# A hybrid decoder layer on eight cores: x loaded behind weights, a root per row block, centring four units ahead, the decay's square on ScalarE

### What does this kernel compute?

```python
z = _rmsnorm(h, g_norm) @ w_in            # a_val, a_glu, a_gate, b_x, b_gate
v = a_val * sigmoid(a_glu)
v = causal_dwconv(v, 31 taps)             # per channel
v = silu(layernorm(v)) * silu(a_gate)
xb = causal_dwconv(b_x, 4 taps)
r, i = sigmoid(xb @ w_r + b_r), sigmoid(xb @ w_i + b_i)    # 8 heads of 128
log_a = -8 * r * softplus(-lam)
a = exp(log_a)
hs_t = a_t * hs_{t-1} + sqrt(1 - a_t**2) * (i * xb)_t
h = h + concat(v, hs * silu(b_gate)) @ w_out
h = h + (p @ w_pe) * sigmoid(h @ w_pg)
y = _rmsnorm(h, g_final)
```

### What does the change do?

1. SP waits for the cast of piece 4 before it loads x blocks 8 to 11, and for piece 5 before blocks 12 to 15. GpSimd casts pieces 6 and 7 after the roots of blocks 4 to 7.
2. Each row block has a root of its own. ScalarE's squares, VectorE's scalings and TensorE's turns of blocks 4 to 15 are spread over units 0 to 2; GpSimd scales none. lru(0) moves within unit 2, the first two tap matrices to unit 3.
3. ScalarE squares the decay right behind its Exp; square_a is gone from GpSimd.
4. In units with two convolution tiles and from unit 28 on, conv_half of the early tile comes before lru.
5. The last stats, its ScalarE and VectorE parts and lru(29) move behind the last b_gate tile. Units 28 and 29 (and not 30 and 31) use the glu's free buffers for tanh of b_gate.
6. center runs four tiles ahead of gated, not two.

```diff
+HALF_FIRST = [len(LATE_AT[u]) > 0 or u >= 28 for u in range(NU)]
     def thg_of(u):
-        return thg[u % 2] if u < NU - 2 else th[u % 2]
+        return th[u % 2] if u in (NU - 4, NU - 3) else thg[u % 2]
...
@@ tensor @@
-                if u == NU - 1:
-                    stats(NU - 1)
                 for j, (c, nt) in enumerate(A1_AT[u]):
...
-                    if u == 2:
-                        turn_x(12 + 2 * j)
-                        turn_x(13 + 2 * j)
-                        if j == 1:
-                            turn_xs()
+                if u < 3:
+                    turn_x(4 * u + 4)
+                    turn_x(4 * u + 5)
...
                 inproj(32 + u // 4, u % 4, ("bg", u), e_bg)
-                if u < 2:
-                    turn_x(4 * u + 4)
-                    turn_x(4 * u + 5)
+                if u == NU - 1:
+                    stats(NU - 1)
+                if u < 3:
+                    turn_x(4 * u + 6)
+                    turn_x(4 * u + 7)
+                if u == 2:
+                    turn_xs()
                 if BG_FIRST[u]:
                     gates(u)
-                if u < 2:
-                    turn_x(4 * u + 6)
-                    turn_x(4 * u + 7)
@@ scalar, gate_exp @@
+                act.wait_ge(a_a, u + 1)
+                act.activation(out=a2[u % 2][:], in_=aa[u % 2][:], func=AF.Square).then_inc(a_a2e, 1)
@@ scalar, tanh_bg @@
-                if u >= NU - 2:
+                if u in (NU - 4, NU - 3):
                     act.wait_ge(v_v, NU)
+                elif u >= NU - 2:
+                    act.wait_ge(v_mixB, u - 3)
@@ scalar, gate_sqrt @@
-                act.wait_ge(p_a2, u + 1)
+                act.wait_ge(a_a2e, u + 1)
@@ scalar, the loop @@
+                if u < 3:
+                    square_x(4 * u + 4)
+                    if u > 0:
+                        square_x(4 * u + 5)
                 for j, (c, nt) in enumerate(A1_AT[u]):
                     tanh_glu(c, nt)
                     if u < 4 and j == 0:
                         xb_bias(u)
-                    if u == 0:
-                        square_x(4 + 2 * j)
-                        square_x(5 + 2 * j)
-                    if u == 1 and j == 0:
-                        for k in range(8, 12):
-                            square_x(k)
+                    if u < 3 and j == 0:
+                        if u == 0:
+                            square_x(5)
+                        square_x(4 * u + 6)
+                        if u > 0:
+                            square_x(4 * u + 7)
+                if u == 0:
+                    square_x(7)
+                if u == 2:
+                    square_xs()
...
@@ vector, the loop @@
                 for j, (c, nt) in enumerate(A1_AT[u]):
                     glu(c, nt)
                     if u < 4 and j == 0:
                         xb_half(u)
+                    if u < 3:
+                        pre_row(4 * u + 4 + 2 * j)
+                        pre_row(4 * u + 5 + 2 * j)
+                if u < 3:
+                    uT_scale(4 * u + 4)
+                    uT_scale(4 * u + 5)
+                if u == 2:
+                    pre_row_s()
+                if HALF_FIRST[u]:
+                    for i_ in EARLY_AT[u]:
+                        conv_half(i_)
-                if u >= 2:
+                if 3 <= u < NU - 1:
                     lru(u - 2)
-                for i_ in EARLY_AT[u]:
-                    conv_half(i_)
+                if not HALF_FIRST[u]:
+                    for i_ in EARLY_AT[u]:
+                        conv_half(i_)
                 if not BG_FIRST[u]:
                     b_first(u)
+                if u == 2:
+                    lru(0)
                 bg_silu(u)
-                if u < 2:
-                    uT_scale(4 * u + 4)
-                    uT_scale(4 * u + 5)
+                if u < 3:
+                    uT_scale(4 * u + 6)
+                    uT_scale(4 * u + 7)
...
+                if u == NU - 1:
+                    dve.wait_ge(a_msq, 1)
+                    dve.tensor_tensor(out=m2_i[:], in0=psS[1][:], in1=m2_i[:], op=ALU.subtract).then_inc(v_var, 1)
+                    lru(NU - 3)
...
             lru(NU - 1)
+            center(2)
+            center(3)
...
             for n in range(4, NU + 4):
-                if n - 2 < NU:
-                    center(n - 2)
+                if n < NU:
+                    center(n)
                 gated(n - 4)
@@ gpsimd @@
-            load_wri(0)
-            for n in range(3, RING):
+            for n in range(3, 6):
                 cast(n)
             pool.wait_ge(d_id, 16)
             pool.wait_ge(d_c2, 32)
             diag_b(0)
+            load_wri(0)
+            for k in range(4, 8):
+                root_x(k)
+            for n in range(6, RING):
+                cast(n)
...
             load_wri(1)
             diag_b(1)
-            pre_rows(1)
-            pool.wait_ge(d_mask, 48)
-            taps(0)
-            taps(1)
             for u in range(NU):
+                if u == 3:
+                    pool.wait_ge(d_mask, 48)
+                    taps(0)
+                    taps(1)
...
-                square_a(u)
                 if u < 2:
-                    pre_rows(u + 2)
+                    for k in range(4 * u + 8, 4 * u + 12):
+                        root_x(k)
+                    if u == 1:
+                        root_x(16, NS)
@@ sync @@
             load_x(1)
+            sp.wait_ge(d_cast[4], 16)
             load_x(2)
+            sp.wait_ge(d_cast[5], 16)
             load_x(3)
```

More of the change, by code:

```diff
@@ L376, in build_nc @@
                                         "y", "smp", "stA2"))
-        p_zero, p_xn, p_T, p_dB, p_mul, p_smp, p_a2, p_rs, p_ry = (sem("p_" + n) for n in ("zero", "xn", "T", "dB", "mul", "smp", "a2", "rs", "ry"))
+        p_zero, p_T, p_dB, p_mul, p_smp, p_rs, p_ry = (sem("p_" + n) for n in ("zero", "T", "dB", "mul", "smp", "rs", "ry"))
         block = es.enter_context(nc.Block())
@@ L436, in turn_xs @@
                 ps = bank(("us",))
-                pe.wait_ge(v_xn, 3 * NT + 2)
+                pe.wait_ge(v_xn, 17)
                 for kc in range(8):
@@ L803, in _ @@
                     xb_bias(u)
-                if u == NU - 1:
-                    act.wait_ge(e_stat, NU)
-                    act.activation(out=mean_i[:], in_=psS[0][:], func=AF.Copy).then_inc(a_mean, 1)
-                    act.activation(out=m2_i[:], in_=psS[0][:], func=AF.Square).then_inc(a_msq, 1)
+                if u < 3:
+                    square_x(4 * u + 4)
+                    if u > 0:
+                        square_x(4 * u + 5)
                 for j, (c, nt) in enumerate(A1_AT[u]):
@@ L823, in _ @@
                 tanh_bg(u)
+                if u == NU - 1:
+                    act.wait_ge(e_stat, NU)
+                    act.activation(out=mean_i[:], in_=psS[0][:], func=AF.Copy).then_inc(a_mean, 1)
+                    act.activation(out=m2_i[:], in_=psS[0][:], func=AF.Square).then_inc(a_msq, 1)
                 if BG_FIRST[u]:
@@ L827, in _ @@
                     bx_copy(u + 1)
-                if u == 1:
-                    for k in range(12, 16):
-                        square_x(k)
-                    square_xs()
                 for i_ in LATE_AT[u]:
@@ L889, in pre_row @@
             def pre_row(k):
-                t, r = divmod(k, 4)
-                dve.wait_ge(p_rs, 2 * k + 2 if t == 0 else 2 * t + 8)
+                dve.wait_ge(p_rs, 2 * k + 2)
                 dve.wait_ge(d_x[k], 16)
-                if t >= 2:
+                if k >= 8:
                     dve.wait_ge(e_utr, k - 7)
@@ L897, in pre_row_s @@
             def pre_row_s():
-                dve.wait_ge(p_rs, 2 * NT + 8)
+                dve.wait_ge(p_rs, 34)
                 dve.wait_ge(d_xs, 16)
@@ L1042, in _ @@
                         xb_half(u)
-                    if u == 2:
-                        uT_scale(12 + 2 * j)
-                        uT_scale(13 + 2 * j)
-                        if j == 1:
-                            uT_scale_s()
-                if u < 2:
-                    for k in range(4 * u + 4, 4 * u + 7):
-                        pre_row(k)
-                if u >= 2:
+                    if u < 3:
[10 more added lines that the diff above has]
+                if 3 <= u < NU - 1:
                     lru(u - 2)
-                for i_ in EARLY_AT[u]:
-                    conv_half(i_)
+                if not HALF_FIRST[u]:
+                    for i_ in EARLY_AT[u]:
+                        conv_half(i_)
                 if not BG_FIRST[u]:
                     b_first(u)
+                if u == 2:
+                    lru(0)
                 bg_silu(u)
-                if u < 2:
-                    uT_scale(4 * u + 4)
-                    uT_scale(4 * u + 5)
+                if u < 3:
+                    uT_scale(4 * u + 6)
+                    uT_scale(4 * u + 7)
+                if u == 2:
```

(20 more changed lines are left out.)

32 lines of the change are left out of this document (2 added, 30 removed).

### What does the profiler show before the change?

The page is one execution under the profiler, slowest core; times in us unless marked ns, Lnnn a source line. Parts: engine busy times, 40 slices in busy tenths (PEclk is TensorE's granted clock), DMA queues, the critical chain, the costliest instruction groups (busy, mean ns, idle before and its releaser), DMA issues.

```text
span 778.8 us, 11566 instructions; the slowest of 8 cores (763.5 to 778.8 us)
## 1 busy us (share of the span) xinstructions
PE 667.1 (86%) x3384; PEld 301.1 (39%) x3384; DVE 459.1 (59%) x583; ACT 384.3 (49%) x559; POOL 245.2 (31%) x254
## 2 busy tenths in 40 slices
PE   7657579997997997989989787588899999999982
PEld 3223234443443443433434333233444444444430
DVE  3152463878586675785767868666633564454453
ACT  3323525565564663663666576355624345434341
POOL 3342202436244353353354331455515000000000
PEclk9678779999999998998999999899999999999997
DMA  8960003534536435345373645641292652123111
GB/s 205 213 155 1 0 1 97 98 88 88 103 123 123 136 83 136 80 96 124 92 162 78 157 102 162 192 124 53 62 238 91 164 158 83 59 84 105 58 55 58
DMA packets 52284, 83.47 MB, mean 107 GB/s; under 512 B 9760, under 2 KB 31136, under 8 KB 51504
## 3 DMA queue, kind: packets, MB, share of 16 engines
q1 hardware_dynamic: 42176, 62.95, 27.0%
q0 software_dynamic: 10048, 19.78, 15.4%
HBM read 81.10 MB, written 30.24 MB: 143 GB/s over the span
## 4 chain that ended last, share of the span: by engine, by line
PE 47%; DVE 20%; issue 13%; ACT 12%; DMA 5%; POOL 1%; DVEq 1%; ACTq 0%; SPq 0%; POOLq 0%
PE psg L542 15%; PE psg L453 15%; PE psg L565 7%; DVE xb L960 6%; PE psg L517 3%; DMA ring<-w_in 3%; DVE xb L954 3%; DVE mixB L968 2%; ACT L700 2%; ACT th L700 2%; PE psg L576 2%; ACT bxb L686 2%; PE psg L477 2%; DMA xrow<-x_p 2%; DVE cvh L937 1%
## 5 line engine op out<-in xcount | busy, mean ns | idle before, releaser
L453 PE MATMUL psg<-uT,ring 128*128 128x512 bf16 x1024 | 256.5, 404 | 31.7 <-DMA ring<-w_in 12.2
L453 PEld LDWEIGHTS psg<-uT,ring 128*128 128x128 bf16 x1024 | 102.2, 102 | 169.3 <-issue 69.3
L1168 POOL TENSOR_TENSOR T<-maskb,w_sb 128x1152 bf16<-128x1152 bf16 x32 | 70.7, 2212 | 116.0 <-PE psg L486 114.3
L517 PE MATMUL psg<-uT,ring 128*128 128x512 bf16 x256 | 60.5, 386 | 17.7 <-DVE cvN L983 10.3
L1175 POOL TENSOR_TENSOR asq<-aa 128x512 f32<-128x512 f32 x32 | 35.7, 1116 | 122.0 <-ACT aa L724 122.0
L686 ACT ACTIVATE bxb<-psg 128x512 bf16<-128x512 f32 x32 | 42.1, 1325 | 51.8 <-PE psg L453 51.8
L486 PE MATMUL psg<-vI,T 128*128 128x512 bf16 x288 | 67.5, 378 | 0.0
L565 PE MATMUL psg<-wpg_sb,h1T 128*128 128x512 bf16 (+1 forms) x272 | 61.5, 379 | 2.3 <-ACT h1T L778 2.3
L928 DVE SCALAR_TENSOR_TENSOR vch<-th,psg 128x512 bf16<-128x512 f32 x32 | 21.9, 684 | 70.2 <-ACT th L700 70.2
L542 PE MATMUL psg<-wo_sb,mixB 128*128 128x512 bf16 x256 | 60.5, 379 | 0.0
L542 PE MATMUL psg<-wo_sb,cvN 128*128 128x512 bf16 x240 | 57.0, 379 | 0.0
(11 more groups left out here) (173 smaller groups left out, 1060.0 us busy)
## 6 DMA issues: line engine op xcount, KB each, us to landing
ring<-w_in POOLq DMA_DIRECT2D x40, 256.0 KB, 6.0
xrow<-x_p SPq DMA_DIRECT2D x16, 512.0 KB, 20.1
cscr<-stage SPq DMA_DIRECT2D x32, 256.0 KB
cvN<-cscr SPq DMA_DIRECT2D x8, 1024.0 KB, 11.2
cvh<-x_p SPq DMA_DIRECT2D x16, 512.0 KB, 4.6
y_p<-cvh SPq DMA_DIRECT2D x16, 512.0 KB, 3.5
vscr<-vch SPq DMA_DIRECT2D x8, 512.0 KB, 2.8
vI<-vscr SPq DMA_DIRECT2D x32, 128.0 KB
```

Of the source, the lines that this page charges most:

```text
L453: i = pe.matmul(ps[:], lhsT=w[:, kc * 128:(kc + 1) * 128], rhs=uT[:, kc, nt * TN:(nt + 1) * TN], start=(kc == 0), stop=(kc == 7))
L517: i = pe.matmul(ps[:].rearrange("p (n q) -> p n q", q=128), lhsT=slot_of(32 + c)[:, kc * 128:(kc + 1) * 128], rhs=uT[:, kc, :].rearrange(" ...
L1168: pool.tensor_tensor(out=T[i_ % 2][:].rearrange("p a (b c) -> p (a b) c", c=32), in0=maskb[:].unsqueeze(1).to_broadcast([128, 36, 32]), in ...
```

### How fast was the old version?

| | |
|---|---|
| time, median of 3 runs | 774.93 us (774.38 to 813.93) |
| the profiled execution | 780.37 us |
| its span, core 7, the slowest | 778.8 us |
| the other cores' spans | 763.5 to 777.2 us |
| TensorE busy | 667.1 us (86%) |
| VectorE, ScalarE, GpSimd busy | 459.1 (59%), 384.3 (49%), 245.2 (31%) |

### What happened to the run time?

Change in run time: -3.4%.

The changed kernel takes 748.37 us (median of 4 runs; 774.83 for the kernel before beside it), a ratio of 0.9656, 95% interval 0.9601 to 0.9712. In a second comparison it was 748.86 against 775.33, 0.964 (0.9604 to 0.9675). So 26.5 us are gained where 40 were forecast. The medians count every run, also those in which one die ran at a lower granted clock (here one of 834.77 us), while the ratios leave those out. The profiled execution took 746.2 us, with spans of 737.9 to 744.6 us.

The account below looks back on a forecast made before the run. TensorE was taken to bound the kernel wherever it has work, leaving its holes: 16 + 3 + 18 + 3 = 40 us off 780.4, less 5.4 to the median, gives 735 us; forecast 727 to 742, range 717 to 757.

Parts of the forecast that it names:

- (a): Rival: only the start-up pays, as the chain from tanh through lru to Sqrt limits the loop; 755 us, chance 0.20.
- Start-up: Units 0 to 3: 10 + 5 + 4 - 0.6 - 2 = 16.4 us gained, taken as 16, bounds 11 to 21.
- Weights ahead of x: Start-up: holding eight row blocks of x lets unit 0's last weight piece land at about 35, not 45: 10 us gained.
- Roots per block: Start-up: scalings fall under the projections, gaining 5.0 us for unit 0 and 4.0 for unit 1.
- The Square: Loop: ScalarE's 0.7 us delay per unit hides in a unit pair's 1.6 us slack, costing 0; weight waits give 3 back.
- The 16-bit copy: Two-tile units 8, 12, 16, 20: copy ahead of the recurrence gains 23.2 us less 5.2, so 18; bounds 8 and 23.
- The second term: Two-tile units: a later recurrence, met by GpSimd's second tap product, gives back 1.3 us of each gain, 5.2 of four.
- The lock rule: VectorE and GpSimd lock a shared port pair per instruction; the recurrence's last product waits 2.6 us, making 18 about 13.
- The last units: After the loop: 3.34 us before the final statistics and 5 of waits go, 2 lost to centrings; net 3, bounds -2 and 7.
- (c): Rival: holding x back does nothing, so its 10 us fall to 0 to 2 and the rest stands; 744 us, chance 0.12.
- (b): Rival: more than the sum, everything on TensorE's holes is returned, 56 us; time 719 us, chance 0.13.
- (d): Rival: slower, as the wait between Exp and Square empties ScalarE's pipeline each unit; at 2 us a unit 791, chance 0.03.

Follow-up runs that it names:

- copy first alone: The kernel before with only the 16-bit copy put ahead of the recurrence in units 8, 12, 16 and 20: 757.36 us, ratio 0.9797.
- two undone: The changed kernel with the decay's square back on GpSimd and centring two tiles ahead again: 741.63 us, ratio 0.9569.
- all three: The changed kernel with GpSimd's square, centring two ahead, and every fourth unit's casts ahead of square, diagonals and gate weights: 731.72 us, ratio 0.9445.
- casts first: The changed kernel with GpSimd's two casts ahead of the diagonals and gates' weights in units 3, 7 to 23: 743.09 us, ratio 0.9591.

### Why was the prediction right or wrong?

**Right: side, range, the places of the holes.** 748.4 lies inside 717 to 757 but above the forecast's own 727 to 742, between its centre of 735 and rival (a)'s 755. Of its signs these came: the last piece of unit 0 used at 35.5 and not waited for, unit 2 at 25.9 us, no wait for the 16-bit copy, the wait of 3.34 us before the last statistics gone, the wait for mixA not smaller (11.0 us for the 7.31 of the earlier trace rows), and a gate stage of unchanged pace (67.5 us behind that wait, 67.9 before). Two came out otherwise: unit 4's part began at 107.3, earlier than 109 to 113, and the sign of rival (a), TensorE's wait for the glu's product, grew from 2.7 to 6.4 us. The recurrence's scan meets GpSimd's taps in 12 of 23 units on every core, before and after alike, so that sign of being wrong did not come.

**Start-up: 16 forecast, 14.4 measured, and in part by luck.** "Weights ahead of x, 10" is 3 to 4 by the experiment. The piece did come into use at 35.5 as forecast, but on the median core it had been used at 43.1 and not at the 45.31 of the earlier trace rows, and 4.6 of the 7.6 are not x's; no run shows whose they are. Without this unforeseen gain the start-up would have given some 10 us. Roots per block: unit 1 took 20.3 for 24.2 us from gates to gates, 3.9 for 5.0; unit 2 gained 5.5 where 4.0 - 0.6 was said, unit 3 lost 2.6 where 2 was said. These steps hold in the main.

**The Square: free in the loop, as forecast, but not free.** The prediction named it in the last units but gave it no price there, where no slack of a pair hides it and it sits directly on the way to the reciprocal. That is the largest term that was put at nothing: 5.5 us at the mixed stage, 3.7 of them behind unit 27. The weight waits did fall by more than the 3 forecast (9.3 to 5.1 in units 4 to 26), but the run with the square back gives only 1.6 of that to the Square, and the wait for glu's product grew by 3.7.

**The 16-bit copy: 18 forecast, 13 measured** (13.1 alone, 13.2 by undoing it). The mis-sized term is its first, 15.2 us of waits: those are of core 7, the slowest of that one execution; the median core had 9.2, and 4.5 at the low clock behind all its waits. With the copy first alone the low clock still took 1.5, so 9.2 + 3.0 = 12.2 is what these two held, and 0.9 us less of weight waits makes up the 13.1. The second term, 5.2 given back, did not come at all: in unit 12 of the changed kernel the second taps fall on the product of the input gate (2.56 us at 219.27, 0.68 elsewhere, core 0) and not on the recurrence, and no wait of TensorE follows. The lock rule of the Trainium skill ("SBUF — State Buffer", SBUF: two separate sides) gave 13, and this number came, but not in its way: no wait grew in its place. What it says of single operations the trace does show (core 0 of the changed kernel, VectorE, then GpSimd):

```profile
410.95 2.65 DVE L967 SCALAR_TENSOR_TENSOR mixB<-xb,thg 128x512 bf16<-128x512 f32 x1
```

```profile
410.64 2.11 POOL L1171 TENSOR_TENSOR T<-maskb,w_sb 128x1152 bf16<-128x1152 bf16 x1 [3.43 <-PE psg L481]
```

mixB ends at 413.6, 0.9 after the taps, and takes 2.65 us where it takes 1.05 beside nothing, so it ends about when it would have if it had begun at their end. For single operations the trace thus agrees with the Trainium skill.

**The last units: +3 forecast, -2.9 measured** from unit 27 to the mixed stage. The order there gave 2 to 3.4; two centrings took 3 and not 2; the Square took 3.7. Together these are 3 to 5 lost, in line with the 2.9 within the scatter.

**The sum against the median.** The forecast took 40 us off the slowest core of one execution (778.8 us; the others 763.5 to 777.2) and called the 5.4 us to the median a constant. But cores 7 and 2 were the slowest (778.8 and 777.2) and had the longest waits for the copy (15.2 and 14.0 us; 6.1 to 10.5 on the other six), and just these the change removes. So between the slowest spans of the two executions the gain is 34.2 us, between the medians of the cores at the mixed stage 25.2, and between the timed medians 26.5: much of the shortfall is that one core's stalls were priced as every run's.

**The rivals.** (a), only the start-up pays, was wrong in the main, as the loop gave 13.7, but its chain did begin to bind: ScalarE's Square alone raised the wait for the glu's product by 3.7 us. (c), holding x back does nothing, was half right: 4 and not 10 or 0. (b) and (d) fell: a wait between Exp and Square empties nothing (Square starts 0.09 us after Exp ends) and costs no 1.4 us a unit. What (d) pointed at, a cost of the Square, was real in five units.

### What carries over to other kernels?

Take the price of a stall from all cores, not from the slowest one: its waits are the reason that it is the slowest. An operation that is moved to an idle engine has to be costed anew in the stages before and after the loop, where the idle time that hid it is not there, above all where it precedes a serial end. And on an engine that computes and also issues transfers, put the issue ahead of whatever waits for another engine: that was worth 6.7 us at the mixed stage here ("two undone" to "all three"), more than either undone edit.

### What did the runs show of the hardware?

A wait for weights costs more than its length in some cases, and its length alone does not decide it. In unit 24 sixteen matmuls took 6.42 us behind a wait of 4.17 (core 0), while behind the shorter wait that was left in "casts first" (core 1) they ran at the full clock:

```profile
358.31 3.61 PE L448 MATMUL psg<-uT,ring 128*128 128x512 bf16 x16 [2.26 <-DMA ring<-w_in]
```

In the start-up, behind a hole of the same 2.27 us ahead of unit 1, they did not: before it TensorE had done little but transposes and two gate products since 38.4 us, and the granted clock was 0.53 from 44.5 to 48.1 (core 0).

VectorE's scan, 1.23 to 1.28 us by itself, took 2.81 us beside GpSimd's taps, which ran from 249.96 to 252.12:

```profile
250.39 2.81 DVE L959 TENSOR_TENSOR_SCAN xb<-aa,hst,xb 128x512 f32<-128x512 f32 x1 [0.24 <-DVE xb L953]
```

It ended 1.1 us after them, as mixB did 0.9 after its own. GpSimd's square, 1.1 us in each unit, cost nothing that reached TensorE, although it stretched VectorE's squared copies: with it back these took 46.4 us in all and not 25.1 (32 of them, core 0), and units 6 to 22 kept their length.
